# Head outputs of seven passes transposed by DMAs, and another order of the first loads

## What was changed

In passes 1 to 7 of the prompt, ScalarE writes a normalized head and then starts four transposing DMAs from SBUF to SBUF (128 tokens by 512 features each) that put it into gatedT; TensorE's transposes of these passes are gone, and VectorE multiplies gatedT in place with the gate once all four DMAs have landed. The first pass and the sample pass keep TensorE's transposes. In the first pass, the tasks of the input rows are done one block at a time with the modulation panels between and behind them, and the GpSimd queue waits for the four row blocks before it starts panels 4 and on.

```diff
--- before.py
+++ after.py
@@ -140,10 +140,10 @@
     P, nxt = PROMPT[0], PROMPT[1]
     both = [P, SMP]
     order = []
-    order += [("AS", SMP, 0), ("AR", SMP, (0, 1)), ("AN", SMP, 0), ("M", P, 0), ("M", P, 1), ("AT", SMP, 0)]
-    for b in (0, 2):
-        order += [("AS", P, b), ("AS", P, b + 1), ("AR", P, (b, 2)), ("M", P, b + 2), ("AN", P, b), ("M", P, b + 3), ("AT", P, b), ("AN", P, b + 1),
-                  ("AT", P, b + 1)]
+    order += [("AS", SMP, 0), ("AR", SMP, (0, 1)), ("AN", SMP, 0), ("AT", SMP, 0)]
+    for b in range(4):
+        order += [("AS", P, b), ("AR", P, (b, 1)), ("AN", P, b), ("AT", P, b)] + ([("M", P, b)] if b < 3 else [])
+    order += [("M", P, i) for i in range(3, 6)]
     order += [("M", P, 6), ("M", P, 7), ("MA", P, 0)]
     order += [("AH", X, b) for X in both for b in range(X.nb)]
     def on_both(*tasks):
@@ -593,6 +593,7 @@
         s_out = [sem(f"s_out{i}") for i in range(H)]
         grow_out, seqrow_in, srow_in = ([sem(f"{n}{i}") for i in range(2)] for n in ("grow_out", "seqrow_in", "srow_in"))
         ptm2_in = sem("ptm2_in")
+        ot_in = sem("ot_in")
         hist_out = sem("hist_out")
 
         pe, act, dve, pool = (Steps(1, known.get(n)) for n in ("pe", "act", "dve", "pool"))
@@ -615,6 +616,14 @@
         def cast_loads(u):
 
             return 16 * len([v for v in uses_of_slot(u) if casting(v)])
+        def by_dma(P):
+            return P.idx in range(1, 8)
+        def ot_loads(P, a):
+            return 64 * (H * (P.idx - 1) + a + 1)
 
 
         last_extra = [max(u for u in range(len(USES)) if SLOT[u] == s) for s in range(NS, NS0)]
@@ -876,7 +885,7 @@
                 elif kind == "ON":
                     for rb in range(len(P.rb)):
                         banks.let_go(("o", p, a, rb))
-                elif kind == "OT":
+                elif kind == "OT" and not by_dma(P):
                     for rb, (si, ib, t0, slot) in enumerate(P.rb):
                         if rb % 2 == 0:
                             pt = open_bank("ot", p, a, rb // 2)[:].bitcast(BF16)
@@ -1068,15 +1077,22 @@
                         s.copy(out=Sbf[:, si if P.smp else a % 2, :, :], in_=Sv(P, a, si)).then_inc(act_done, act.step(("Sbf", p, a, si)))
                 elif kind == "ON":
                     s.wait_ge(pool_done, pool.at("rsH", p, a))
-                    if a:
+                    if by_dma(P) and (a or p > 1):
+                        s.wait_ge(ot_in, ot_loads(P, a - 1))
+                    elif a:
                         s.wait_ge(pe_done, pe.at("ot", p, a - 1, len(P.rb) - 1))
-                    elif p and not P.smp:
+                    elif by_dma(P):
                         s.wait_ge(pe_done, pe.at("ot", p - 1, 3, 3))
                     for rb in range(len(P.rb)):
                         sl = 4 + rb if P.smp else rb
                         s.activation(out=onv(P, rb), in_=bank("o", p, a, rb)[:n, :], func=AF.Identity,
                                      bias=rsH[:n, a % 2, sl, 1:2], scale=rsH[:n, a % 2, sl, 0:1]) \
                             .then_inc(act_done, act.step(("free", "o", p, a, rb), ("onb", p, a, rb)))
+                    if by_dma(P):
+                        for rb in range(4):
+                            s.wait_ge(act_done, act.at("onb", p, a, rb))
+                            s.dma_start_transpose(out=gatedT[:, a * 4:(a + 1) * 4, rb * 128:(rb + 1) * 128], in_=onb[:, rb, :]) \
+                                .then_inc(ot_in, 16)
                 elif kind == "C":
                     u, y = tv(P, 2 * (a % 2)), tv(P, 2 * (a % 2) + 1)
                     if a >= 2:
@@ -1290,6 +1306,14 @@
                         v.bn_aggr(out=mv[:n, 1, sl + rb, :], in_=st6[:n, 1, sl + rb, 0, :]).then_inc(dve_done, dve.step(("head", p, a)))
                 elif kind == "OT":
                     v.wait_ge(act_done, act.at("sg", p, a))
+                    if by_dma(P):
+                        v.wait_ge(ot_in, ot_loads(P, a))
+                        for rb in (0, 2):
+                            o = gatedT[:, a * 4:(a + 1) * 4, rb * 128:rb * 128 + 256]
+                            v.tensor_tensor(out=o, in0=o, in1=sgv(P, a)[:, :, rb * 128:rb * 128 + 256], op=ALU.mult) \
+                                .then_inc(dve_done, dve.step(("gated", p, a, rb + 1)))
+                        continue
                     for rb in range(0, len(P.rb), 2):
                         v.wait_ge(pe_done, pe.at("ot", p, a, rb + 1))
                         t0, pt = rb * n, bank("ot", p, a, rb // 2)[:].bitcast(BF16)[:, 0:8 * n]
@@ -1466,11 +1490,15 @@
                 if which < 3:
                     offset(mv[:nb, which, sl:sl + k, 0], rs[:nb, sl:sl + k, :], *[("rs", which // 2, P.idx, b0 + i) for i in range(k)])
 
-            for u in AT_START:
-                cast_panel(u)
             q.memset(nhalf[:], -0.5).then_inc(pool_done, pool.step())
             q.memset(uh[:, 0:2, :, :], 0.0).then_inc(pool_done, pool.step())
             q.memset(ah[:, 0:2, :, :], 0.0).then_inc(pool_done, pool.step())
+            for u in AT_START:
+                if u == 4:
+                    for b in range(4):
+                        q.wait_ge(x_in[0][b], 16)
+                cast_panel(u)
             late = []
             for (kind, P, a), uses in zip(ORDER, NEXT_USES):
                 p, T, n = P.idx, P.T, P.n
```

## The program it belongs to

```python
o = _head_norm(o)                                   # (o - mean) * rsqrt(var + eps), per token and head
y_ret = (jax.nn.silu(g) * o.reshape(B, L, 2048)) @ w_o_ret
u = c_gate * x_in
y_conv = (b_gate * causal_dwconv(u)) @ w_o_conv
merged = sigmoid(gate_ret) * y_ret + sigmoid(gate_conv) * y_conv
x = layer_norm(ALPHA * x + g_t * (merged @ w_out + b_out))
x = layer_norm(ALPHA * x + g_c * conv_ffn(x * (1 + sc_c) + sh_c))
```

## Where the time went without the edit

| | before |
|---|---|
| time, median of 3 runs (lowest to highest) | 3230.54 us (3186.32 to 3419.77) |
| the profiled execution: its own time / span of its slowest core | 3190.4 us / 3188.9 us |
| TensorE busy in that span | 2994.6 us (94%) |
| VectorE / ScalarE / GpSimd busy | 1741.0 (55%) / 900.1 (28%) / 741.5 us (23%) |
| share of TensorE in the chain that ended last | 79% |
| DMA bytes, mean rate | 518.45 MB, 163 GB/s |
| granted TensorE clock of the eight cores | 0.971 to 0.982 of full speed |

### Profiler output for the unedited kernel

How to read it: one execution, slowest core, us unless ns; L and a number is a source line. 1 busy time by engine, 2 the same in 40 slices (tenths; PEclk the granted TensorE clock), 3 DMA queues, 4 the chain that set the end, 5 groups by cost and what they waited for, 6 DMA issues and landing times.

```text
span 3188.9 us, 51988 instructions; the slowest of 8 cores (3164.8 to 3188.9 us)
## 1 busy us (share of the span) xinstructions
PE 2994.6 (94%) x15921; PEld 1439.3 (45%) x16216; DVE 1741.0 (55%) x3464; ACT 900.1 (28%) x1532; POOL 741.5 (23%) x1072
## 2 busy tenths in 40 slices
PE   4888978799899999999999999999999999999987
PEld 2444444344354445444454445444444445444443
DVE  3455176356364665556564665556564665556365
ACT  2222133123241224312341224312341224312131
POOL 2112443411143011510133013210133011510131
PEclk9987999899999999999999999999999999999999
DMA  9997989676888354443644354443644354443533
GB/s 180 200 208 150 207 159 178 147 188 163 227 210 220 120 171 153 156 148 120 212 166 159 119 187 157 153 139 106 205 153 159 119 171 153 155 149 120 178 115 124
DMA packets 148459, 518.45 MB, mean 163 GB/s; under 512 B 18784, under 2 KB 19296, under 8 KB 147424
## 3 DMA queue, kind: packets, MB, share of 16 engines
q1 hardware_dynamic: 122736, 428.16, 40.0%
q0 software_dynamic: 23760, 86.52, 17.9%
q10 hardware_dynamic: 1696, 0.42, 0.1%
HBM read 526.64 MB, written 74.90 MB: 189 GB/s over the span
## 4 chain that ended last, share of the span: by engine, by line
PE 79%; DVE 8%; issue 4%; DMA 3%; ACT 3%; POOL 2%; SPq 0%; DVEq 0%; POOLq 0%; ACTq 0%
PE ps L949 17%; PE ps L964 9%; PE ps L894 8%; PE ps L902 7%; PE ps L917 7%; PE ps L833 6%; PE ps L810 6%; PE ps L824 6%; PE ps L910 3%; PE ps L928 3%; PE ps L860 2%; PE ps L873 1%; DVE tmp L1314 1%; DMA yp<-xa 1%; PE ps L864 1%
## 5 line engine op out<-in xcount | busy, mean ns | idle before, releaser
L949 PE MATMUL ps<-hT,ring 128*128 128x512 bf16 (+2 forms) x2890 | 564.9, 354 | 9.7 <-DVE gbuf L1147 4.1
L949 PEld LDWEIGHTS ps<-hT,ring 128*128 128x128 bf16 x2944 | 271.9, 98 | 298.6 <-issue 9.6
L1369 DVE SCALAR_TENSOR_TENSOR tmp<-ps,fwt,tmp 128x511 f32<-128x511 f32 x352 | 263.2, 748 | 219.7 <-POOL tmp L1572 167.7
L894 PE MATMUL ps<-hT,ring 128*128 128x512 bf16 (+1 forms) x1529 | 334.4, 373 | 16.7 <-ACT mergedT L1077 10.5
L964 PE MATMUL ps<-ring,gbuf 128*128 128x512 bf16 x1289 | 289.9, 382 | 6.2 <-DVE tmp L1395 2.6
L833 PE MATMUL ps<-hT,ring 128*128 128x512 bf16 (+1 forms) x1141 | 235.7, 363 | 15.4 <-DVE gbuf L1318 9.2
L894 PEld LDWEIGHTS ps<-hT,ring 128*128 128x128 bf16 x1568 | 148.4, 100 | 191.1 <-issue 37.6
L917 PE MATMUL ps<-gbuf,ring 128*128 128x512 bf16 x968 | 227.0, 384 | 6.8 <-DMA ring<-wbf 5.5
L1325 DVE TENSOR_TENSOR tmp<-tmp,ps 128x512 f32<-128x512 f32 x128 | 87.7, 686 | 261.8 <-PE ps L917 166.6
L824 PE MATMUL ps<-ring,hT 128*128 128x512 bf16 (+1 forms) x940 | 220.7, 385 | 6.4 <-DVE S_p L1284 2.0
L902 PE MATMUL ps<-hT,ring 128*128 128x512 bf16 (+1 forms) x1007 | 220.7, 372 | 5.4 <-DMA ring<-wbf 4.5
(11 more groups left out here) (204 smaller groups left out, 3856.3 us busy)
## 6 DMA issues: line engine op xcount, KB each, us to landing
ring<-wbf SPq DMA_DIRECT2D x611, 512.0 KB, 3.8
ring<-wpan POOLq DMA_DIRECT2D x109, 512.0 KB, 9.2
wbf<-ring SPq DMA_DIRECT2D x82, 512.0 KB, 7.7
xa<-xp SPq DMA_DIRECT2D x32, 512.0 KB, 6.2
xa<-wpan POOLq DMA_DIRECT2D x32, 512.0 KB, 13.7
yp<-xa SPq DMA_DIRECT2D x32, 512.0 KB, 7.0
ring<-wmod POOLq DMA_DIRECT2D x17, 512.0 KB, 16.0
wbf<-xa SPq DMA_DIRECT2D x12, 512.0 KB, 9.8
```

The costliest lines, as they stand in the source:

```text
L894: i = t.matmul(ps[:, 0:T], lhsT=wk[:, kc * 256 + off:kc * 256 + off + 128], rhs=h[:, kc, 0:T], start=kc == 0, stop=kc == 7)
L949: i = t.matmul(ps[:, t0:T], lhsT=wf[:, kc * 256 + off:kc * 256 + off + 128], rhs=h[:, kc, t0:T], start=kc == 0, stop=kc == 7)
L1369: v.scalar_tensor_tensor(out=y[:, o + 2 - k:o + L], in0=fa[:, o:o + L - 2 + k], scalar=fwt[:, f, k:k + 1], in1=y[:, o + 2 - k:o + L], op0= ...
```

## A guess before measuring

TensorE, busy 94% of the span, was taken as the bound. Terms of -30 (transposes), +7 (saving counted twice), +28 (head 3) and +8 gave about +13 us: 3,205 us, 8 times in 10 between 3,160 and 3,285.

## Measured

New time over old: 1.0514, so slower.

| | before | after |
|---|---|---|
| fast runs after over fast runs before | | 1.0514, 95% interval 1.0284 to 1.0743 |
| the profiled execution: its own time / span of its slowest core | 3190.4 / 3188.9 us | 3329.69 / 3328.1 us |
| lowest time in the comparison | 3179.09 us | 3329.69 us |
| median of all runs | 3208.43 us | 3494.48 us |
| TensorE busy (share of the span) | 2994.6 us (94%) | 2997.7 us (90%) |

The kernel is slower by 3 to 7%; the two profiled executions differ by 139 us, 4.4%.

A forecast was written before the change was run, and what follows sets the result against it.

The forecast's parts named there:

- Saving: TensorE, seven later passes: taking out each head's sixteen transposes saves 1.06 us, 30 us over 28 heads, all on the path.
- Last head: Head 3 of seven passes: last DMA lands near 1170 us, products end 4 us later than before, 28 us in all.
- Heads 0 to 2: Seven later passes: at least 5 us of projections before the first reader, so little shows, 5 to 10 us in all.
- Start: First pass: hT needs all eight modulation panels; reordered rows and their wait leave a small gap, 0 to +4 us.
- The slower rival: A transpose holds ScalarE's queue or DMA rings, 10 us a head; TensorE idles, 3,320 us; slower by over 2%: 0.28.

## Looking back

### Why the prediction was wrong

The forecast was no change that counts, 3,205 us; the profiled execution took 3329.69 us and the ratio is 1.0514.

The main cause is the last head of each pass. Its transposing DMAs take 8.9 to 18.3 us from the ready head to the last landing, and only 2 us of matmuls stand before their reader, so TensorE idles 12.2 us a pass in the mean of seven passes (85.7 us in all). With the DMAs kept for that head alone, a quarter of them, the kernel took 1.0325 times the time before (interval 1.0229 to 1.0421).

- **Saving.** The 16 transposes of a head were taken at 1.06 us, 30 us in all. Nearly right: they are gone, but the next matmul used to begin 0.89 us after the first of them (1164.98 to 1165.87 us), so each head gave back 0.9 us and not 1.06, 25 us in all.
- **Last head.** The step was "the last lands near 1170 us", 4 us lost a pass: a guess of 0.5 us to start a DMA, and 3.4 us to land from another transfer's row, 4.9 us in all. This term failed. A start held ScalarE's queue for 1.24 us (median); the last start ended 5.7 us after the head was ready and its landing came 6.8 us after that, 12.5 us in all (means of seven passes on one core). With two of the four DMAs the wait fell from 10.0 to 4.6 us a pass on one core and from 10.9 to 6.5 us on another: the last start then ended 0.6 to 0.8 us after the head was ready, and its landing took as long as before. So the starts in a row carry about half of the wait and the landing the other half. What stretches single landings to 16.8 us, against 2.5 us at best, was not isolated.
- **Clock.** No term stood for it. After the idle time the granted clock of the next stretch was 0.62, a mean between the two levels of 1.2 and 2.4 GHz, and its sixteen matmuls took 5.48 us instead of 3.62. The projections of a pass (both outputs, all eight columns) took 43.4 to 44.0 us of TensorE against 41.5 before (six cores), 13 to 17 us in seven passes.
- **Heads 0 to 2.** "Little to show there, 5 to 10 us" failed in its reason. It looked at the distance to the reader of the transposed head, which was long enough. The cost came from ScalarE's next task, the copy that starts the convolution and empties a PSUM bank, 3.5 us behind the last activation where it had followed at once. With these heads by DMA and the last over TensorE, passes took 362.0 to 363.7 us against 358.6 although some 3 us of transposes were saved: 6 to 8 us of cost a pass, some 50 us in seven. With DMAs that nobody reads beside TensorE's transposes, the kernel took 1.0264 times the time before.
- **Start.** "0 to +4 us" was too small. With the new start alone the ratio was 1.0055 (1.0000 to 1.0109), about 18 us. The bytes were judged rightly: the last modulation panel landed at 43.4 to 46.9 us on the eight cores, before at 42.6 to 47.4. The order of tasks was not read. The wait for the rows, taken for a small gap, held GpSimd until 28.25 us with its part of the row statistics behind it, so the first row transposes came some 10 us later (35.5 to 36.8 instead of 24.6 to 27.4 us on the eight cores); and statistics, GpSimd, ScalarE, TensorE and back to VectorE became a loop of 6.6 us for each block. The first projection's input came 15 us later, some 10 of them there by the first row transposes; no run tries the two apart.
- **The slower rival.** The way named as the strongest, DMAs that hold ScalarE's queue or the rings for 10 us a head, with 12 us of idle in seven heads, 3,320 us in all, is near to what came, in part by luck: the idle time at the last head was as it had it (12.2 us a pass), behind the other heads it was some 1.5 us a head and not 4, and the start, which it left out, cost 18 us. Slower by over 2% got 0.28, since the row of a plain 128 KB transfer was taken for a transposing one.

The parts add up. One pass grew by 16.4 us: 11.3 us of wait at the last head (over six passes of one core), 2.0 us of slower matmuls behind it, 4.6 us of waits behind heads 0 and 2, 2.6 us of slower matmuls elsewhere, most of them in the products that follow these waits, less 3.9 us of transposes on this core, is 16.6 us. The slower matmuls took up what the transposes gave back, so TensorE's busy time did not fall. Seven passes at 16.4 us make 115 us, the start 18 us: 133 us of the 139 us between the profiled executions.

The Trainium skill says of DMAs started on several engines (DMA: Bandwidth & Descriptors, Issuing engines are not separate DMA queues) that this saves only the time to start a DMA, "which is usually small relative to the DMA itself". This trace does not agree for transposing DMAs: 1.24 us to start one is not small against the 2.5 to 5.1 us from that start to the landing (minimum and median).

### What to carry to other kernels

Price a transfer that replaces engine work twice: by the way from producer to reader at the place where the reader stands closest, and by the time that its starts take from the engine that issues it, with what stands next in that engine's program. Here 1.06 us of TensorE for each head was traded for four DMA starts that held ScalarE's queue for 5 us and more, and for 9 to 18 us between the last head and its landing. When tasks are reordered on engines that run in order, follow one block through all of them before counting bytes, and see what stands behind a new wait in the program of the engine that waits.

### What the runs showed of the hardware

A transposing DMA of 128 KB holds the queue that starts it for 1.24 us (median), and four in a row took 4 x 1.24 = 5 us or more. It is made of many small packets: the page counts 62624 packets on ScalarE's queue after and 1696 before, so 60928 / 112 = 544 for one DMA, about 240 bytes each.

```profile
q1 hardware_dynamic: 122736, 428.16, 39.7%
...
q10 hardware_dynamic: 62624, 15.11, 3.3%
```

By the share of the DMA engines' time (last column) ScalarE's queue took 3.3 / 15.11 = 0.22% per MB and SyncE's, mostly weight loads, 39.7 / 428.16 = 0.093%: 2.4 times as much. The Trainium skill states that transposing DMAs on this chip "are as fast as regular DMAs" (Advanced Engine Details and Errata, X-Bar Transpose (TRN2)). By this share they were not, beside 512 KB weight loads; no run has a plain SBUF to SBUF transfer of the same size to set beside them.

Reading the transposed head from SBUF instead of PSUM gained VectorE nothing: 1.29 us for the two products of a head in both timelines.
